# Prompt attention in a hybrid decoder step: the two key halves of a block merged by a maximum ahead of the softmax, one transpose a block, products with triangles on GpSimd

**Profile.** One profiled execution on the slowest core, in us unless ns is written; L12 is line 12 of the kernel. 1 busy time (PEld: TensorE's weight loads), 2 busy tenths in 40 slices (PEclk: granted clock), 3 DMA queues, 4 the chain that ended last, 5 costly groups with the idle time before them and its releaser, 6 DMA issues.

```text
span 2114.8 us, 36417 instructions
## 1 busy us (share of the span) xinstructions
PE 2064.1 (98%) x15579; PEld 1801.1 (85%) x15579; DVE 921.4 (44%) x1415; ACT 665.7 (31%) x1156; POOL 55.7 (3%) x95
## 2 busy tenths in 40 slices
PE   5999999999999999989999999999999999999998
PEld 2589999999999656669999999999999999985676
DVE  3544736456374322245552525343444435363223
ACT  3224534444353212245222223222222222241221
POOL 0000000000000100000000000000000000001000
PEclk8999999999999999999999999999999999999999
DMA  9972112221211878745222231313232223228522
GB/s 361 397 256 103 62 65 87 76 82 62 81 61 61 309 279 317 302 175 191 81 104 83 76 124 43 134 69 120 83 120 83 100 78 106 83 99 336 214 80 104
DMA packets 57600, 298.44 MB, mean 141 GB/s; under 512 B 6248, under 2 KB 6656, under 8 KB 30256
## 3 DMA queue, kind: packets, MB, share of 16 engines
q1 hardware_dynamic: 47760, 252.33, 32.1%
q0 software_dynamic: 8976, 43.57, 5.9%
q10 hardware_dynamic: 720, 0.36, 0.1%
HBM read 277.19 MB, written 23.11 MB: 142 GB/s over the span
## 4 chain that ended last, share of the span: by engine, by line
PE 96%; DMA 1%; DVE 1%; ACT 1%; issue 0%; DVEq 0%; ACTq 0%
PE PJ L853 57%; PE PJ L1115 15%; PE MX L1045 3%; PE PJ L1137 2%; PE PJ L880 2%; PE MX L974 2%; PE MX L1081 1%; PE MX L983 1%; PE MX L997 1%; PE MX L822 1%; DMA obuf<-in_w_front 1%; PE MX L1284 1%; PE MX L1272 1%; DMA gT<-in_g_T 1%; PE MX L1287 1%; PE MX L1247 0%
## 5 line engine op out<-in xcount | busy, mean ns | idle before, releaser
L853 PE MATMUL PJ<-h_hi,w_hi 128*128 128x272 f32 x3200 | 674.8, 292 | 0.0
L853 PE MATMUL PJ<-h_hi,w_lo 128*128 128x272 f32 x3200 | 662.3, 288 | 0.0
L853 PE MATMUL PJ<-h_lo,w_hi 128*128 128x272 f32 x3200 | 660.0, 288 | 0.0
L853 PEld LDWEIGHTS PJ<-h_hi,w_hi 128*128 128x128 f32 x3200 | 502.6, 188 | 17.1 <-issue 13.7
L853 PEld LDWEIGHTS PJ<-h_lo,w_hi 128*128 128x128 f32 x3200 | 502.6, 188 | 0.0
L853 PEld LDWEIGHTS PJ<-h_hi,w_lo 128*128 128x128 f32 x3200 | 500.0, 189 | 0.0
L1832 DVE TENSOR_TENSOR w_lo<-raw,w_hi 128x2048 fp32r<-128x2048 f32 x94 | 215.4, 2291 | 300.0 <-ACT w_hi L1386 299.6
L1115 PE MATMUL PJ<-w_hi,h_hi 128*128 128x512 f32 x448 | 183.3, 409 | 0.0
L1386 ACT ACTIVATE w_hi<-raw 128x2048 fp32r<-128x2048 f32 x94 | 179.3, 1908 | 9.4 <-PE PJ L880 7.8
L1115 PE MATMUL PJ<-w_hi,h_lo 128*128 128x512 f32 x448 | 176.5, 394 | 0.0
L1115 PE MATMUL PJ<-w_lo,h_hi 128*128 128x512 f32 x448 | 176.2, 393 | 0.0
(11 more groups left out here) (364 smaller groups left out, 2075.1 us busy)
## 6 DMA issues: line engine op xcount, KB each, us to landing
arena<-in_w_ada SPq DMA_DIRECT2D x64, 1024.0 KB, 6.5
raw<-in_w_in_mlstm SPq DMA_DIRECT2D x52, 1024.0 KB, 4.9
raw<-in_w_in_attn SPq DMA_DIRECT2D x36, 1024.0 KB, 4.9
obuf<-in_w_front SPq DMA_DIRECT2D x32, 1024.0 KB, 8.3
raw<-in_w_out_attn SPq DMA_DIRECT2D x16, 1024.0 KB, 8.5
raw<-in_w_out_mlstm SPq DMA_DIRECT2D x16, 1024.0 KB, 4.9
obuf<-in_w_in_mlstm SPq DMA_DIRECT2D x12, 1024.0 KB, 8.4
arena<-in_state_C POOLq DMA_DIRECT2D x8, 1024.0 KB, 6.7
```

The lines of the kernel that those rows point to most:

```text
L853: last = mm(PJ[:, 2 * pair + f, 0:HT], w, h[:, k, HT * f:HT * f + HT], start=(k == 0 and n == 0), stop=(k == KT - 1 and n == 2))
```

**Timings so far.**

| what | before |
|---|---|
| time, median of 3 runs | 2118.84 us (2116.89 to 2120.47) |
| profiled execution's own time | 2116.39 us |
| its span, granted TensorE clock | 2114.8 us, 0.993 |
| PE busy | 2064.1 us (98%) |
| DVE busy | 921.4 us (44%) |
| ACT busy | 665.7 us (31%) |
| POOL busy (all of it DMA issues) | 55.7 us (3%) |
| PE's share of the chain that ended last | 96% |
| exponential, 128 x 257 (line 1486) | 504 ns, 128 times |
| copy out of PSUM, 128 x 512 and 128 x 384 (line 1475) | 597 and 488 ns |
| scores, 64 x 256 matmuls (line 974) | 256 matmuls |

**Computes.**

```python
nb = t // ATT_BLOCK                                   # 4 blocks of 128 queries
qb = q.reshape(bn, nb, ATT_BLOCK, ATT_KV_HEADS, ATT_GROUP, ATT_HEAD_DIM)
kk = jnp.concatenate([<keys of the block before, zeros for the first>, kb], axis=2)   # 256 keys
d = qi + ATT_BLOCK - ki
valid = (d >= 0) & (d < WINDOW) & (blk * ATT_BLOCK - ATT_BLOCK + ki >= 0)             # WINDOW = 128
bias = jnp.where(valid[:, None, None], -slopes * d.astype(jnp.float32), -jnp.inf)
s = jnp.einsum('...qhgd,...khd->...hgqk', q, k) * (ATT_HEAD_DIM ** -0.5) + bias
mx = jnp.maximum(jnp.max(s, axis=-1, keepdims=True), sink)
p = jnp.exp(s - mx)
p = p / (jnp.sum(p, axis=-1, keepdims=True) + jnp.exp(sink - mx))
o = jnp.einsum('...hgqk,...khd->...qhgd', p, v)
```

**Patch.** After the bias, the left 128 columns of each block's scores (keys of the block before) are merged into the right 128 (keys of the block) by an elementwise maximum: for each query and each column, one of the two keys at most is inside the window. The row maximum, the exponential and the scaling then run over 128 columns and the sink instead of 256 and the sink. TensorE transposes one 128 x 128 tile per head and block, for both heads ahead of the value products and scores of the point. ScalarE copies the four tiles of the pair out of PSUM at once, and GpSimd multiplies each head's two tiles by two triangles of ones and zeros into the operand of the value product, which stays as it was. The triangles are a new constant, loaded once.

```diff
+    c[:, C_TRI:C_TRI + P], c[:, C_TRI + P:C_TRI + 2 * P] = s > t, s <= t
...
@@ GpSimd
+            pool.dma_start(area(A0, "tri"), const[:, C_TRI:C_TRI + 256]).then_inc(mask_in, 16)
+
+            def fold_out(m):
+
+                for x in range(16):
+                    dst = PT[x % 2].rearrange("p (b k q) -> p k b q", b=2, k=2)
+                    if x % 2 == 0:
+                        pool.wait_ge(ptf_done, val(0, 8, m, x // 2 + 1))
+                        if x:
+                            pool.wait_ge(pv_ready, val(0, 8, m, x // 2))
+                    pool.tensor_tensor(dst, ptf[:, x % 2].unsqueeze(1).broadcast_to([P, 2, 2, P]),
+                                       tri.unsqueeze(2).broadcast_to([P, 2, 2, P]), ALU.mult).then_inc(pt_done, 1)
...
+            pool.wait_ge(mask_in, 48)
             caches(0)
...
                 caches(r + (c + 1))
+                fold_out(it)
...
             store_kv((None, GR - 1))
+            fold_out((None, GR - 1))
@@ TensorE
             def p_turn(m, x):
                 pe.wait_ge(pn_ready, val(0, 32, m, 2 * x + 2))
                 if x:
-                    pe.wait_ge(pt_done, val(0, 16, m, x))
-                for c in range(0 if x // 2 % 2 else 1, 4):
-                    last = tr(MX[:, 2, P * c:P * c + P], PP[x % 2][:, c // 2, P * (c % 2):P * (c % 2) + P], ident)
+                    pe.wait_ge(ptf_done, val(0, 8, m, x // 2))
+                for bl in range(2):
+                    at = 2 * P * (x % 2) + P * bl
+                    last = tr(MX[:, 2, at:at + P], PP[x % 2][:, bl, P:2 * P], ident)
                 last.then_inc(tr_ready, 1)
...
                 if 12 <= p < 28 and p % 2 == 0:
                     p_turn(m, p - 12)
+                    p_turn(m, p - 11)
                 if p >= 14 and p % 2 == 0:
                     pv(m, (p - 14) // 2)
                 if 10 <= p < 26 and p % 2 == 0:
                     scores(m, (p - 10) // 2)
-                if 12 <= p < 28 and p % 2 == 0:
-                    p_turn(m, p - 11)
@@ ScalarE
-                            act.wait_ge(tr_ready, val(0, 16, m, x + 1))
-                            if x >= 2 and x % 2 == 0:
-                                act.wait_ge(pv_ready, val(0, 8, m, x // 2))
-                            lead = 0 if x // 2 % 2 else P
-                            fn(PT[x % 2][:, lead:], MX[:, 2, lead:], ACT.Copy).then_inc(pt_done, 1)
+                            if x % 2 == 0:
+                                act.wait_ge(tr_ready, val(0, 16, m, x + 2))
+                                if x:
+                                    act.wait_ge(pt_done, val(0, 16, m, x))
+                                fn(ptf, MX[:, 2, :].rearrange("p (x b q) -> p x b q", x=2, b=2),
+                                   ACT.Copy).then_inc(ptf_done, 1)
...
-                                pb = PP[x % 2][:, bl, :]
+                                pb = PP[x % 2][:, bl, P:PB]
                                 fn(pb, pb, ACT.Exp, bias=st[:, o + bl:o + 1 + bl],
                                    accum_out=st[:, o + 6 + bl:o + 7 + bl]).then_inc(pexp_ready, 1)
@@ VectorE
-                dve.wait_ge(mask_in, 32)
+                dve.wait_ge(mask_in, 48)
...
+                chain(tt(pb[:, :, P:2 * P], pb[:, :, P:2 * P], pb[:, :, 0:P], ALU.max))
                 dve.wait_ge(sink_set, val(0, 16, m, x + 1))
-                dve.tensor_reduce(st[:, o:o + 2], pb, AX, ALU.max, negate=True).then_inc(pmax_ready, 1)
+                dve.tensor_reduce(st[:, o:o + 2], pb[:, :, P:PB], AX, ALU.max, negate=True).then_inc(pmax_ready, 1)
...
-                    q = pb[:, bl, 0:2 * P]
+                    q = pb[:, bl, P:2 * P]
                     ts(q, q, st[:, o + 12 + bl:o + 13 + bl], 0.5, ALU.mult, ALU.mult).then_inc(pn_ready, 1)
```

More of the change, by code:

```diff
@@ L104 @@
 C_NEGD, C_NEGS = C_FIX, C_FIX + 768
-C_L0 = C_NEGS + 320
+C_TRI = C_NEGS + 320
+C_L0 = C_TRI + 256
 C_CM, C_SM, C_BM = C_L0, C_L0 + 128, C_L0 + 160
@@ L182 @@
               ("vks", 256), ("kout", P), ("ckT", 1024), ("cv", 1024), ("qs2", P + 16), ("pts", 512), ("ptn", 512),
-              ("os", P), ("sm", 32), ("tz", T), ("soft", 1540), ("negd", 768), ("negs", 320)])
+              ("os", P), ("sm", 32), ("tz", T), ("soft", 1540), ("ptf", 512), ("negd", 768), ("negs", 320), ("tri", 256)])
 A1 = offsets([("q", T), ("k", T), ("v", 2 * T), ("vtok", 4 * DV), ("wk", 4 * P), ("R", T), ("RB", TP), ("RS", 3 * TS), ("ksv", 3 * P), ("wks", 2 * P), ("wbh", 8), ("wbq", 16),
@@ L293, in trunk @@
         negd, negs = area(A0, "negd"), area(A0, "negs")
+        ptf = area(A0, "ptf").rearrange("p (x b q) -> p x b q", x=2, b=2)
+        tri = area(A0, "tri").rearrange("p (k q) -> p k q", k=2)
         q1, k1, v1 = area(A1, "q"), area(A1, "k"), area(A1, "v").rearrange("p (a t) -> p a t", a=2)
@@ L385, in trunk @@
                                                       sem("pexp_ready"), sem("pn_ready"))
-        tr_ready, pt_done, pv_ready = sem("tr_ready"), sem("pt_done"), sem("pv_ready")
+        tr_ready, ptf_done, pt_done, pv_ready = sem("tr_ready"), sem("ptf_done"), sem("pt_done"), sem("pv_ready")
         om_done, zg_done = sem("om_done"), sem("zg_done")
@@ L2058, in layer0 @@
                                 attend(m, attend_points(e, i))
-            LOOP_D = 4 + 3 + 16 * (1 + 1)
+            LOOP_D = 4 + 3 + 16 * (2 + 1)
             layer0("l0p", it0, None)
```

**After the run.** The kernel needs nearly the same time, 0.34% more.

The changed kernel takes 2124.69 us (median of 9 runs, 2123.84 to 2126.4) against 2118.0 us (9 runs) before: slower, by a ratio of 1.0034 with a 95% interval of 1.0025 to 1.0042. The profiled execution took 2126.4 us, its span is 2124.8 us.

A forecast was written before the change was run, and what follows sets the result against it. The prediction took TensorE to bound the stretch. From 2118.8 us it subtracted 18.7 leaving TensorE and added 20.8 of softmax waits, giving 2121; with something for GpSimd it said 2122 us, range 2107 to 2136.

The forecast's parts named there:

- What leaves TensorE: Over 32 steps, 15.4 us of turns saved plus 3.4 us of transposes' waiting: about 18.7 us off TensorE's order.
- a second turn: TensorE's second transpose turn in each of 32 steps, forecast to go: 0.48 us with three transposes, 0.59 with four.
- The place of the wait: TensorE waits at the second head's turn where VectorE splits weights first: softmax takes 6.2 us, matmuls after the scores 6.02.
- The size of that wait without GpSimd: TensorE's wait for the softmax: about 1.3 us in four steps of each group, 16 in all, 20.8 us.
- the next weight split starts about 0.45 us later: On VectorE, because the exponentials end later; the maximum was estimated to cost more than the shorter reduction saves.
- the shorter exponentials: With shorter scalings, they give back at the softmax's end the 0.5 us that two heads' maxima make.
- the hand-over to the maximum: On VectorE, 0.12 us on top of 0.42 us for the maximum, against 0.27 us saved by the shorter reduction.
- TensorE's arrival: TensorE reaches the wait for the softmax 0.6 us earlier than before the change.
- GpSimd: "something": GpSimd's products have most of a step to finish; slowing of VectorE unknown, could only lengthen waits; raised 2121 to 2122 us.
- the direction: Whole kernel: slower given chance 0.41, faster by over 0.2% 0.34, within 0.2% 0.25.

**Why the prediction was right, and which of its terms were mis-sized.**

The main cause of the slowdown: VectorE's new maximum is held up by GpSimd's multiplications with the triangles, which costs 13.4 us. With those multiplications replaced by filling zeros the kernel took 2111.27 us instead of 2124.69, less than the 2118.0 before the change; with the multiplications in place and the maximum reading the left half's scores from PSUM, without their bias, 2110.09 us. As a sum: 12.7 us leave TensorE, the softmax chain by itself makes it wait 6.0 us, and the held maxima 13.4 us more: 2118.0 - 12.7 + 6.0 + 13.4 = 2124.7.

Point by point:

- **What leaves TensorE: 18.7 us forecast (the second turns less one transpose in every other step, and 3.4 us of waiting).** Too large: 12.7 us. The step that failed: the forecast let the whole 0.48 or 0.59 us of a second turn go, but 0.15 us of it was TensorE's restart after the scores, which whatever comes next pays. With both turns ahead of the scores, the 48 projection matmuls behind them take 6.2 us instead of 6.02. With the zeros, two steps without a wait take 17.26 us against 17.84 before, so 0.58 us in each of 16 pairs of steps, 9.3 us, and the 3.4 us of waiting. As a check, with neither the multiplications nor the second head's turn ahead of the value products, two steps took 17.17 us, which by the same count gives 2103.9 us; measured were 2103.85, with no wait at the transposes.
- **The place of the wait.** Right in the changed kernel; with the zeros one of the four head groups doesn't wait. With both heads' turns ahead, the whole softmax of a pair must fit into the projection matmuls behind its scores, and where a weight split comes first it doesn't. The chain of the changed kernel runs through softmax, exponential, weight split and softmax again, 19.0 us for two steps, where TensorE alone needs 17.26. Putting the second head's turn back behind the scores brought 8.1 us with the multiplications and 7.4 us without.
- **The size of that wait without GpSimd: 1.3 us in 16 steps, 20.8 us.** Far too large: about 6.0 us, that is 2111.27 less the 2105.3 that 2118.0 - 12.7 leaves. With the zeros TensorE waited in 12 steps, for about 0.5 us each, idle and restart together; in the fourth group it never waited. There the weight split starts 6.56 us after the scores (594.82 less 588.26) instead of 7.21; one thing that differs is that ScalarE empties the projection block ahead of it in one copy, 0.51 us from its start to the split's, where the other groups have three copies and 0.90 us. Two steps of the forecast failed here. One is that the next weight split starts about 0.45 us later: counted from the end of the scores VectorE's part of it started 7.11 us later before the change (364.81 less 357.70) and 7.21 with the zeros (347.81 less 340.60), some 0.1 us more, because the shorter exponentials (0.40 us instead of 0.50), which the prediction credited to the end of the softmax alone, also let the split begin, and the hand-over to the maximum took 0.04 us instead of 0.12. The other is TensorE's arrival, some 0.4 us later than forecast by the same restart, as two projections lie in the loop, each 0.2 us longer than the 6.02 counted.
- **GpSimd: "something", about 1 us in the sum.** Far too small: 13.4 us. The multiplications finish in time, as said; what was missing is that they hold up the softmax. Each of them takes 1.29 us where nothing holds it, and a maximum beside one takes 0.74 to 1.09 us instead of 0.43. In each pair of steps of the first three groups one maximum is held ahead of the weight split and one behind it, about 0.53 and 0.66 us, both on the path that TensorE waits for: 1.2 us in a loop of 19.0.

So the forecast took 6.0 us too much off TensorE, put 14.8 us too much on the softmax chain and 12 us too little on GpSimd. These errors nearly cancel: that 2122 us came close to 2124.7 was luck, and so in part was the direction. The softmax chain, on which the forecast rested for "slower", would by itself have left the kernel 6.7 us faster than before. The forecast did say that GpSimd could only lengthen the waits, and that no row showed by how much; before the change GpSimd did nothing but issue DMAs.

What the maximum meets is described in the Trainium skill, page "SBUF — State Buffer", section "Who interferes with whom": VectorE and GpSimd share a pair of SBUF ports, a VectorE instruction with two SBUF inputs needs it against a GpSimd instruction that reads SBUF, and the one that starts first keeps it to its end. The traces agree on three sides: the maximum beside a multiplication takes 1.09 us and ends 0.29 us after it; the multiplication beside the weight split, which started first, takes 2.91 us; and the maximum with one operand in PSUM keeps 0.42 us in the middle of a multiplication. The same section of the Trainium skill says that a GpSimd instruction that only writes SBUF does not contend with such a VectorE instruction. The traces agree: with neither the multiplications nor the second head's turn ahead, a maximum of two SBUF operands kept 0.43 us inside a 0.53 us filling with zeros.

**What to carry to other kernels.**

Work moved to an idle engine is not free when that engine shares a port with one on the path: look at which instructions will run beside it and where their operands lie, and give the one on the path an operand in PSUM, which brought 14.6 us in the run that left out the bias of the left half. Moving the other out of its time is a second way, not shown here: with the second turn put back, the multiplications moved and fell on other maxima. Where a saving takes work from the bounding engine and puts a dependency ahead of it, add up the whole loop of the other engines (here softmax, weight split, softmax) against that engine's own period; busy shares of 44% and 30% hid a loop that was full. And before a restart is counted as saved, look at what will stand in its place: here the 0.15 us of the second turn went over to the projection as 0.2 us, so the turn that stood late in the step cost nothing for the slack that it gave.

**What the runs showed of the hardware that was not expected.**

- VectorE's 128 x 256 maximum of two SBUF operands took 0.42 to 0.43 us alone and up to 1.54 us beside GpSimd's multiplications; with one operand in PSUM it took 0.42 to 0.43 us beside them, and with both in SBUF 0.43 us beside GpSimd's filling with zeros.
- GpSimd's 128 x 512 multiplication took 1.29 us alone and 2.9 us when it came after VectorE's 2.29 us weight split had begun; even a product of one column took 1.75 us there instead of 0.19.
- Two transposes cost TensorE 0.22 us in the first block of a step and 0.37 us after the scores; where none follow the scores, the 48 projection matmuls take 6.2 us instead of 6.02.
